# A hybrid attention and convolution block with experts: when VectorE multiplies the last modulation units of the first mixer, and how TensorE sums the queries' squares

## The chip, the cores and the metric

One core of one Trainium2 chip runs the whole program. The metric is the device time of one execution in microseconds, lower is better. The kernel before takes 876.28 us (median of 3 runs, 876.06 to 876.82).

## The reference, cut to what matters

256 tokens of width 1024 in float32 pass two layers. Each layer mixes (layer 0 by attention with low-rank queries and keys, layer 1 by a convolution) and then sends each token to two of 16 experts. All norms are modulated by a vector `mod_all` that comes from one conditioning vector `c` and a large weight matrix, 24 units of 1024x512 in the kernel.

```python
mod_all = jnp.einsum('bd,lde->lbe', jax.nn.silu(c), ada_w) + ada_b[:, None, :]
for i in range(DEPTH):                       # 2
    shift1, scale1, gate1, shift2, scale2, gate2 = jnp.split(mod_all[i][:, None, :], 6, axis=-1)
    h = rms_norm(x, norm1_g[i]) * (1 + scale1) + shift1
    y = mla_mixer(h, ...) if i % 2 == 0 else conformer_conv_mixer(h, ...)
    x = x + gate1 * y
    h = rms_norm(x, norm2_g[i]) * (1 + scale2) + shift2
    gates = route(h, router_w, router_bias)  # 2 of 16 experts
    x = x + gate2 * moe_ffn(h, gates, w_gate[i], w_up[i], w_down[i])

# in mla_mixer: 8 heads, a query or key is 128 + 64 (rope) wide
q = (c_q @ w_uq).reshape(b, s, N_HEADS, QK_HEAD_DIM)
q = rms_norm(q, qk_q_g)                      # over the 192 values of a head
k = rms_norm(k, qk_k_g)
# rope on the last 64, causal softmax over 256 keys, then @ w_o
```

## The kernel before, in words

Each engine runs its own list of instructions, written out by hand; semaphores tie them. Features lie on the partitions (8 blocks of 128), tokens on the free axis.

**Weights.** SyncE loads 2 MB units into 7 ring slots, in one fixed order (`unit_plan`), plus two extra slots while the experts run. It waits in order: a unit's DMA is issued when the unit that last held its slot has been used (`wait_released`). The last units of the first mixer are ada 12 and 13, wo 0, ada 14, wo 1, ada 15, 16 and 17. The first seven expert units take the slots of ada 13, ada 14, wo 0, ada 15, wo 1, ada 16, ada 17 in that order. An ada unit 4 to 15 is released by VectorE's `ada_part`, wo by `proj_done`. The extra slots wait for the gather of the tokens and for the slot weights (`wait_token_rows`).

**Modulation.** For units 4 to 15, `ada_products(a)` on VectorE (L1270, L1272) multiplies and adds the unit's eight 128x512 blocks into one of two accumulators (`ada_products`, `ada_partials`, by turns). `ada_sum(a)` on TensorE (L504) then sums it over the partitions in four matmuls with one column, and lets the accumulator be written again. Units 12 to 15 are the second group on VectorE; `ada_store(2)` adds their bias and is needed for the later norm.

**Queries.** `queries(i)` (L636) makes two blocks of 128 columns a call, 12 matmuls, in the order 4, 5 (the rope parts), 0, 1, 2, 3. ScalarE writes them out with a gain and squares them (L1079, L1080). The sums of squares per token and head go to PSUM bank 5 as [token, head]: `q_sum_of` (L686 rope, L690 heads) takes the squares as the stationary operand, with 8 or 1 moving columns. These small matmuls stand between the query matmuls, and the last four behind the first scores. ScalarE takes the root of 128x16 (L1040), VectorE the reciprocal (L1415) and the scale (L1417), and softmax starts.

**Attention.** Scores of three heads ahead (`attn_scores`, L707, L708), softmax in two parts on VectorE and ScalarE (L1424 to L1439, L1117), transposes (L716), values (L727, L728). VectorE does `softmax(h + 1)` before `normalise(h)`.

**Output projection.** `project(0, i, ...)` (L779) makes a quarter (two blocks, 16 matmuls). Before the fourth quarter, and between its two halves, TensorE turns the updated residual into token rows (L736) and adds the router's logits (L743, L752). `add_projected` on VectorE waits for each quarter and updates the residual (L1310). Products of unit 13 stand ahead of it, those of 14 ahead of the third and those of 15 ahead of the fifth residual update; on TensorE the sums of 13, 14 and 15 stand behind the first quarter, behind the second, and between the halves of the fourth.

Key sums of squares (`k_stats`, L649, L652) already use another form: a stationary selector of 32 columns whose column j is ones, four column groups of the array for heads g and g + 4, and all 256 tokens moving. The sums lie with heads on partitions.

## Time and profile before

| | before |
|---|---|
| median of 3 runs | 876.28 us |
| the profiled execution's own time | 876.71 us |
| its span | 874.9 us |
| TensorE busy | 755.0 us (86%) |
| VectorE busy | 334.5 us (38%) |
| ScalarE busy | 199.4 us (23%) |
| bytes moved by DMA | 284.25 MB, mean 325 GB/s |
| chain that ended last | TensorE 71%, DMA 21% |

The busy shares are averages over stages with different limits: the mixers are bound by TensorE and its waits, most of the first layer's experts by the weight stream. TensorE counts as busy at either of its two clocks. What the change is worth has to be read in the first mixer, which ends near 217 us, and in how what follows hangs on it.

### The profile page before, as it was taken

The numbers are of one execution on the slowest core, as the hardware profiler recorded it, in microseconds if no ns is written. First come the engines' busy times: TensorE is split into PE (matmuls) and PEld (weight loads), VectorE is DVE, ScalarE is ACT, GpSimd is POOL, SyncE is SP. The second block draws the span as 40 slices with busy tenths as digits, with TensorE's granted clock in tenths as the row PEclk, the third lists the DMA queues.
The fourth block names the chain that finished last, engine by engine and source line by source line (L and its number), as shares of the span: only waits on it lengthen the run. The fifth ranks groups of instructions, "written<-read, shape, count | busy, mean of one in ns | idle before, by whom it ended". The sixth has DMA issues, their size and how long they took to land.

```text
span 874.9 us, 25576 instructions
## 1 busy us (share of the span) xinstructions
PE 755.0 (86%) x11317; PEld 591.1 (68%) x11317; DVE 334.5 (38%) x918; ACT 199.4 (23%) x404; POOL 2.0 (0%) x17
## 2 busy tenths in 40 slices
PE   3899999979897998576998999999797899878775
PEld 3487796768565776354776788768585688656553
DVE  0379683633631221101223499931451122211112
ACT  2223113401422121010222554050242122111100
POOL 0000000000000000000000000000000000000000
PEclk9999996979899999979999899998899999998978
DMA  9999996046679999999999680085559997999995
GB/s 354 378 392 389 387 387 256 11 165 227 271 291 416 423 419 421 419 418 424 417 389 369 216 290 1 2 329 248 193 196 422 422 418 308 423 418 423 414 424 227
DMA packets 70671, 284.25 MB, mean 325 GB/s; under 512 B 3520, under 2 KB 11840, under 8 KB 62016
## 3 DMA queue, kind: packets, MB, share of 16 engines
q1 hardware_dynamic: 70592, 283.05, 82.1%
q8 instruction: 67, 1.10, 0.5%
q14 instruction: 12, 0.10, 0.0%
HBM read 281.99 MB, written 1.05 MB: 324 GB/s over the span
## 4 chain that ended last, share of the span: by engine, by line
PE 71%; DMA 21%; issue 3%; DVE 2%; SPq 2%; ACT 1%; DVEq 0%
PE ps L975 15%; PE ps L992 8%; DMA ring<-w_down 7%; PE ps L779 7%; DMA ring<-w_up 7%; PE ps L865 6%; PE ps L956 5%; DMA ring<-w_gate 4%; PE ps L636 4%; PE ps L563 3%; DMA ring<-w_dqkv 2%; PE ps L845 2%; PE ps L985 2%; PE ps L920 2%; PE ps L491 2%
## 5 line engine op out<-in xcount | busy, mean ns | idle before, releaser
L975 PE MATMUL ps<-ring,work 128*32 128x128 f32 x4992 | 166.6, 288 | 52.9 <-issue 22.5
L975 PEld LDWEIGHTS ps<-ring,work 128*32 128x32 f32 x4992 | 150.9, 116 | 70.3 <-issue 50.9
L1756 DVE TENSOR_TENSOR work<-ps,work 128x128 f32<-128x128 f32 x47 | 13.7, 292 | 226.3 <-PE ps L975 226.3
L1200 ACT ACTIVATE work<-ps 128x128 f32<-128x128 f32 x47 | 13.0, 277 | 366.9 <-PE ps L975 366.9
L992 PE MATMUL ps<-ring,work 128*32 128x256 f32 x992 | 64.2, 396 | 5.8 <-DMA ring<-w_down 4.0
L956 PE MATMUL ps<-work 32*128 32x256 f32 x816 | 63.2, 424 | 5.0 <-issue 2.0
L1200 ACT ACT_TABLE_LOAD x47 | 60.3, 1283 | 0.9
L1497 DVE SCALAR_TENSOR_TENSOR work<-work,vecs 128x256 f32<-128x256 f32 x142 | 59.5, 480 | 0.8
L865 PE MATMUL ps<-hT,ring 128*128 128x256 f32 x256 | 56.1, 380 | 0.0
L865 PEld LDWEIGHTS ps<-hT,ring 128*128 128x128 f32 x256 | 48.4, 190 | 8.7 <-issue 2.2
L992 PEld LDWEIGHTS ps<-ring,work 128*32 128x32 f32 x992 | 36.6, 114 | 23.6 <-DMA ring<-w_down 4.8
L956 PEld LDWEIGHTS ps<-work 32*128 32x128 f32 x816 | 39.6, 197 | 19.0 <-issue 14.9
L975 PE MATMUL ps<-expert_slots,work 128*32 128x128 f32 x1024 | 33.6, 282 | 5.2 <-issue 2.6
L992 PE MATMUL ps<-expert_slots,work 128*32 128x256 f32 x512 | 33.6, 390 | 4.9 <-DMA expert_slots<-w_down 3.1
L636 PE MATMUL ps<-work,ring 128*128 128x256 f32 x144 | 36.8, 403 | 0.0
L1766 DVE COPY work<-ps 128x256 f32<-128x256 f32 x47 | 20.0, 424 | 39.7 <-PE ps L992 39.7
L985 PE MATMUL ps<-consts,work 128*32 128x128 f32 x752 | 32.4, 288 | 3.1 <-issue 3.1
L975 PEld LDWEIGHTS ps<-expert_slots,work 128*32 128x32 f32 x1024 | 30.0, 114 | 6.7 <-DMA expert_slots<-w_up 3.5
L1758 DVE COPY work<-ps 128x128 f32<-128x128 f32 x47 | 13.7, 292 | 51.2 <-PE ps L981 51.2
L1760 DVE TENSOR_SCALAR work<-ps,work 128x256 f32<-128x256 f32 x47 | 22.8, 484 | 25.1 <-PE ps L985 25.1
L1272 DVE SCALAR_TENSOR_TENSOR ada_partials<-ring,silu_c_padded,ada_partials 128x512 f32<-128x512 f32 x42 | 31.6, 752 | 1.5
L1272 DVE SCALAR_TENSOR_TENSOR ada_products<-ring,silu_c_padded,ada_products 128x512 f32<-128x512 f32 x42 | 31.6, 752 | 1.5
(286 smaller groups left out, 905.2 us busy)
## 6 DMA issues: line engine op xcount, KB each, us to landing
ring<-w_gate SPq DMA_DIRECT2D x32, 2048.0 KB, 26.5
ring<-ada_w SPq DMA_DIRECT2D x24, 2048.0 KB, 16.4
ring<-w_up SPq DMA_DIRECT2D x22, 2048.0 KB, 27.4
ring<-w_down SPq DMA_DIRECT2D x22, 2048.0 KB, 29.0
expert_slots<-w_up SPq DMA_DIRECT2D x10, 2048.0 KB, 29.6
expert_slots<-w_down SPq DMA_DIRECT2D x10, 2048.0 KB, 30.9
ring<-pw SPq DMA_DIRECT2D x8, 1024.0 KB, 14.2
ring<-w_uq SPq DMA_DIRECT2D x3, 1536.0 KB, 18.5
```

Of the source, the lines that this page charges most:

```text
L563: ins = mm(PS[:, b, m * T:(m + 1) * T], w[:, k, c:c + P], hT[:, k, :], start=(k == 0), stop=(k == KD - 1))
L636: ins = mm(PS[:, b, a * T:(a + 1) * T], w[:, k, c:c + P], latT[:, k, :], start=(k == 0), stop=(k == KQ - 1))
L779: ins = mm(PS[:, i, m * T:(m + 1) * T], w[:, k, c:c + P], x[:, k, :], start=(k == 0), stop=(k == KD - 1))
L865: ins = mm(PS[:, n % 3, m * T:(m + 1) * T], w[:, k, c:c + P], hT[:, k, :], start=(k == 0), stop=(k == KD - 1))
L956: ins = mm(acc, ysb[r, j * P:(j + 1) * P], wpb[r, :], start=(start and j == 0), stop=(last and j == 1))
L975: ins = mm(PS[BLK * q:BLK * q + BLK, i, 0:P], hgb[:, k, :], w[:, k, q * P:(q + 1) * P], start=(k == 0), stop=(k == KD - 1))
L985: ins = mm(PS[BLK * q:BLK * q + BLK, 0, t * P:(t + 1) * P], wtb[:, t, :], ident, start=True, stop=True)
L992: ins = mm(PS[BLK * q:BLK * q + BLK, 3, 0:T], aT[:, k * BLK:(k + 1) * BLK], down[:, k, q * T:(q + 1) * T], start=(k == 0), stop=(k == KF - 1))
L1200: A(sg, PS[:, 0, 0:P], ACT.Silu).then_inc(silu_done[l], 1)
L1272: ins = v.scalar_tensor_tensor(out=acc[:], in0=w[:, k, :], scalar=sc[:, k, ADA_ROW0:ADA_ROW0 + 1], in1=acc[:], op0=ALU.mult, op1=ALU.add)
L1497: tick(v.scalar_tensor_tensor(out=cacc[:, c, :], in0=x, scalar=w, in1=cacc[:, c, :], op0=ALU.mult, op1=ALU.add))
L1760: v.tensor_scalar(wpb, PS[:, 0, 0:T], mask[:, bass.ds(j[0], 1)], None, ALU.mult).then_inc(wpb_ready[l], 1)
```

## The change

It has three parts.

1. `ada_products(13)` moves from behind the attention to ahead of the query scales, and `ada_products(14)` and `(15)` to directly behind the attention, ahead of all of `add_projected`. TensorE's `ada_sum(13)` moves to head 6, behind `ada_sum(12)`; 14 and 15 follow the first and second quarter.
2. The query sums take the form of the key sums. `q_rope_sums` (8 matmuls, with selectors `sel_q` for the upper or lower half of the partitions) follows the rotations, `q_head_sums(0)` follows `queries(2)` and `q_head_sums(1)` the first scores. No small matmuls stand between the query matmuls any more.
3. Since the sums now lie with heads on partitions, ScalarE takes the root of 128x256 and `q_turn_roots` transposes it in two pieces behind the second scores. VectorE's reciprocal reads the transposed roots from PSUM in two instructions. GpSimd sets `sel_q` with five memsets at the start.

```diff
-            def queries(i, sums=()):
+            def queries(i):
...
-                        if a or i == 2:
-                            for x in islice(sums, 1 + (i < 3)):
-                                q_sum_of(*x)
...
-            def q_sum_of(kind, i, t):
-
-                if kind == "rope":
-                    if i == t == 0:
-                        pe.wait_ge(bc_used, 4)
-                        pe.wait_ge(item_stored, 15)
-                    mm(PS[:, 5, t * HEADS:(t + 1) * HEADS], sq_rope[:, i, t * P:(t + 1) * P],
-                       con_("psel", HEADS, HEADS * i), start=(t == i == 0), stop=False)
-                else:
-                    pe.wait_ge(item_stored, 16 + i // 2)
-                    ins = mm(PS[:, 5, t * HEADS + i:t * HEADS + i + 1], sq[:, i, t * P:(t + 1) * P], ones[:, 0:1],
-                             start=False, stop=(i == HEADS - 1 and t == 1))
-                    if i == HEADS - 1 and t == 1:
-                        ins.then_inc(q_sum, 1)
...
+            def q_rope_sums():
+
+                pe.wait_ge(bc_used, 4)
+                pe.wait_ge(item_stored, 15)
+                pe.wait_ge(sel_heads, 11)
+                for j in range(2):
+                    for g in range(4):
+                        h = g + 4 * j
+                        mm(PS[BLK * g:BLK * g + BLK, 5, 0:T], sel_q[:, h % 2, j, :], sq_rope[:, h // 2, :], start=(j == 0),
+                           stop=False)
+
+            def q_head_sums(j):
+
+                pe.wait_ge(item_stored, 17 + 2 * j)
+                for g in range(4):
+                    ins = mm(PS[BLK * g:BLK * g + BLK, 5, 0:T], sel_k[:, j, :], sq[:, g + 4 * j, :], start=False,
+                             stop=(j == 1))
+                if j:
+                    ins.then_inc(q_sum, 1)
+
+            def q_turn_roots():
+
+                pe.wait_ge(q_root, 1)
+                for t in range(NT):
+                    ins = tr(PS[:, 5, T + t * P:T + (t + 1) * P], root[:, t * P:(t + 1) * P], ident)
+                ins.then_inc(q_turned, 1)
...
-                        if mx == 0:
-                            ada_sum(15)
...
-                queries(1, q_sums("rope", range(PAIRS)))
+                queries(1)
                 q_turns()
+                q_rope_sums()
                 ada_sum(10)
-                queries(2, q_sums("head", (0, 1, 2, 3)))
+                queries(2)
+                q_head_sums(0)
                 ada_sum(11)
-                queries(3, q_sums("head", (4, 5)))
+                queries(3)
                 for h in range(3):
                     attn_scores(h)
                     if h == 0:
-                        for x in q_sums("head", (6, 7)):
-                            q_sum_of(*x)
+                        q_head_sums(1)
+                    if h == 1:
+                        q_turn_roots()
...
                         ada_sum(12)
+                        ada_sum(13)
...
-                        ada_sum(13 + i)
+                        ada_sum(14 + i)
...
-                root_of(root[:, 0:NT * HEADS], PS[:, 5, 0:NT * HEADS], QK).then_inc(q_root, 1)
+                root_of(root[:, 0:T], PS[:, 5, 0:T], QK).then_inc(q_root, 1)
...
-                    if mx == 0 and k in (2, 4):
-                        ada_products(13 + k // 2)
...
-                dve.wait_ge(q_root, 1)
-                v.reciprocal(rstd[:, 0:NT * HEADS], root[:, 0:NT * HEADS]).then_inc(q_recip, 1)
+                dve.wait_ge(q_turned, 1)
+                roots = PS[:, 5, T:2 * T].rearrange("p (t g c) -> p t g c", t=NT, c=BLK)
+                scales = rstd[:, 0:NT * HEADS].rearrange("p (t j g) -> p t j g", t=NT, j=2)
+                for j in range(2):
+                    ins = v.reciprocal(scales[:, :, j, :], roots[:, :, :, j])
+                ins.then_inc(q_recip, 1)
...
                 ada_products(12)
+                ada_products(13)
                 query_scales()
...
-                ada_products(13)
+                ada_products(14)
+                ada_products(15)
                 add_projected(0, 0)
```

How the instructions now stand, at three places. Line numbers of the changed kernel are its own; its L505 is the sum of a unit (L504 before), L673 the rotations (L676), L713 and L714 the scores (L707, L708), L783 the projection (L779), L1284 and L1286 the products (L1270, L1272), L1324 the residual update (L1310).

TensorE, the query calls 2 and 3 around the sum of unit 11 (L504). Before:

```order
L690 MATMUL ps<-consts,work 128x1 x2
L636 MATMUL ps<-work,ring 128x256 x8
L504 MATMUL ps<-consts,ada_partials 128x1 x4
L636 MATMUL ps<-work,ring 128x256 x7
L690 MATMUL ps<-consts,work 128x1
L636 MATMUL ps<-work,ring 128x256
```

and now, from the query calls 0 and 1 on to the end of call 3:

```order
L636 MATMUL ps<-work,ring 128x256 x24
L673 MATMUL ps<-mixer_high,consts 128x256 x4
L685 MATMUL ps<-work,sel_query_rope 32x256 x8
L505 MATMUL ps<-consts,ada_products 128x1 x4
L636 MATMUL ps<-work,ring 128x256 x12
L692 MATMUL ps<-work,sel_head 32x256 x4
L505 MATMUL ps<-consts,ada_partials 128x1 x4
L636 MATMUL ps<-work,ring 128x256 x12
```

The small sums between the query matmuls (L690 here, L686 in query call 1) are gone; eight matmuls for the rope parts (L685) stand behind the rotations and four (L692) behind query call 2.

VectorE, from unit 12 to the first softmax. Before:

```order
L1270 TENSOR_SCALAR ada_products<-ring,silu_c_padded 128x512
L1272 SCALAR_TENSOR_TENSOR ada_products<-ring,silu_c_padded,ada_products 128x512 x7
L1415 RECIPROCAL rstd<-root 128x16
L1417 TENSOR_SCALAR mixer_high<-rstd 128x16
L1424 SCALAR_TENSOR_TENSOR work<-ps,mixer_high,consts 128x128
L1424 SCALAR_TENSOR_TENSOR work<-ps,mixer_high,consts 128x256
```

and now:

```order
L1284 TENSOR_SCALAR ada_products<-ring,silu_c_padded 128x512
L1286 SCALAR_TENSOR_TENSOR ada_products<-ring,silu_c_padded,ada_products 128x512 x7
L1284 TENSOR_SCALAR ada_partials<-ring,silu_c_padded 128x512
L1286 SCALAR_TENSOR_TENSOR ada_partials<-ring,silu_c_padded,ada_partials 128x512 x7
L1430 RECIPROCAL rstd<-ps 128x2x4 x2
L1433 TENSOR_SCALAR mixer_high<-rstd 128x16
L1440 SCALAR_TENSOR_TENSOR work<-ps,mixer_high,consts 128x128
```

Unit 13 (accumulator `ada_partials`) stands between unit 12 and the query scales, and the reciprocal is in two pieces and reads PSUM.

VectorE, from the end of the attention to the last residual updates. Before:

```order
L1310 SCALAR_TENSOR_TENSOR XT<-ps,mods,XT 128x256 x2
L1270 TENSOR_SCALAR ada_products<-ring,silu_c_padded 128x512
L1272 SCALAR_TENSOR_TENSOR ada_products<-ring,silu_c_padded,ada_products 128x512 x7
L1310 SCALAR_TENSOR_TENSOR XT<-ps,mods,XT 128x256 x2
L1270 TENSOR_SCALAR ada_partials<-ring,silu_c_padded 128x512
L1272 SCALAR_TENSOR_TENSOR ada_partials<-ring,silu_c_padded,ada_partials 128x512 x7
L1310 SCALAR_TENSOR_TENSOR XT<-ps,mods,XT 128x256 x2
L1250 TENSOR_TENSOR mods<-ps,vecs 128x16
L1310 SCALAR_TENSOR_TENSOR XT<-ps,mods,XT 128x256 x2
```

and now:

```order
L1284 TENSOR_SCALAR ada_products<-ring,silu_c_padded 128x512
L1286 SCALAR_TENSOR_TENSOR ada_products<-ring,silu_c_padded,ada_products 128x512 x7
L1284 TENSOR_SCALAR ada_partials<-ring,silu_c_padded 128x512
L1286 SCALAR_TENSOR_TENSOR ada_partials<-ring,silu_c_padded,ada_partials 128x512 x7
L1311 TENSOR_TENSOR work<-vecs,norm_gain 128x128
```

with the six residual updates together further down:

```order
L1321 MEMSET work 128x256
L1324 SCALAR_TENSOR_TENSOR XT<-ps,mods,XT 128x256 x6
L1264 TENSOR_TENSOR mods<-ps,vecs 128x16
L1324 SCALAR_TENSOR_TENSOR XT<-ps,mods,XT 128x256 x2
```

Units 14 and 15 (the rows with `ada_products` and `ada_partials` of L1270 and L1272) have left the places between the residual updates and stand ahead of the router's gains (L1311).

## Rows read from the trace of the kernel before

**Rows 1.** Windows: stretch, length, busy us (count) by engine, PEclk, DMA share, GB/s.

```profile
262.00:412.00 150.00, 113.86 (x2642) 89.14 (x2633) 25.63 (x81) 21.84 (x28) 0.00 (x0) 0.92 1.01 420
```

**Rows 2.** Timeline of SyncE's DMA issues: start, us, engine, line, operation.

```profile
245.69 0.33 SPq L458 DMA_DIRECT2D expert_slots<-w_up  x1
```

**Rows 3.** Timeline of TensorE, output projection: start, us; idle before and releaser behind.

```profile
170.26 7.07 PE L779 MATMUL ps<-hT,ring 128*128 128x256 f32 x32
177.16 0.95 PE L504 MATMUL ps<-consts,ada_partials 128*128 128x1 f32 x8
177.97 7.15 PE L779 MATMUL ps<-hT,ring 128*128 128x256 f32 x32
191.22 1.86 PE L504 MATMUL ps<-consts,ada_products 128*128 128x1 f32 x8 [6.09 <-DVE ada_products L1272]
192.95 9.54 PE L779 MATMUL ps<-hT,ring 128*128 128x256 f32 x32
202.32 1.04 PE L736 MATMUL ps<-consts,XT 128*128 128x128 f32 x8
...
206.91 3.70 PE L779 MATMUL ps<-hT,ring 128*128 128x256 f32 x16
```

**Rows 4.** Windows of 4 us, columns as in rows 1.

```profile
136.00:140.00 4.00, 4.00 (x23) 2.82 (x21) 0.43 (x3) 1.96 (x4) 0.00 (x0) 0.97 1.05 386
140.00:144.00 4.00, 4.00 (x9) 2.25 (x10) 3.17 (x12) 1.88 (x6) 0.00 (x0) 0.50 1.05 387
...
152.00:156.00 4.00, 4.00 (x20) 2.87 (x18) 1.62 (x6) 1.63 (x6) 0.00 (x0) 0.82 0.00 0
...
188.00:192.00 4.00, 0.78 (x4) 0.78 (x4) 3.81 (x7) 0.00 (x0) 0.00 (x0) 0.50 0.00 0
```

**Rows 5.** Timeline of VectorE, output projection.

```profile
168.09 5.48 DVE L1272 SCALAR_TENSOR_TENSOR ada_partials<-ring,silu_c_padded,ada_partials 128x512 f32<-128x512 f32 x7
...
185.17 0.49 DVE L1270 TENSOR_SCALAR ada_products<-ring,silu_c_padded 128x512 f32<-128x512 f32 x1 [5.73 <-PE ps L779]
```

**Rows 6.** Timeline of TensorE, attention: first scores, last sums, four heads' transposes.

```profile
136.12 0.38 PE L707 MATMUL ps<-work,mixer_high 128*128 128x128 f32 x2
...
138.10 1.05 PE L690 MATMUL ps<-consts,work 128*128 128x1 f32 x8
...
145.89 0.90 PE L716 MATMUL ps<-consts,work 128*128 128x128 f32 x3
...
151.61 0.85 PE L716 MATMUL ps<-consts,work 128*128 128x128 f32 x3
...
155.51 0.49 PE L716 MATMUL ps<-consts,work 128*128 128x128 f32 x3
...
158.58 0.49 PE L716 MATMUL ps<-consts,work 128*128 128x128 f32 x3
```

**Rows 7.** Timeline of VectorE, start of the softmax.

```profile
125.51 5.48 DVE L1272 SCALAR_TENSOR_TENSOR ada_products<-ring,silu_c_padded,ada_products 128x512 f32<-128x512 f32 x7
139.50 0.25 DVE L1415 RECIPROCAL rstd<-root 128x16 f32<-128x16 f32 x1 [8.51 <-ACT root L1040]
...
142.25 0.74 DVE L1424 SCALAR_TENSOR_TENSOR work<-ps,mixer_high,consts 128x128 f32<-128x128 f32 x2 [0.66 <-PE ps L708]
...
144.15 0.35 DVE L1439 TENSOR_SCALAR work<-work 128x256 f32<-128x256 f32 x1
```

**Rows 8.** DMA issues between 90 and 101 us: KB each, median us to landing.

```profile
ring<-ada_w SPq DMA_DIRECT2D x2, 2048.0 KB, 19.5
```

**Rows 9.** Timeline, all engines, key sums and their root.

```profile
88.24 1.07 PE L649 MATMUL ps<-work,sel_head 128*32 128x256 f32 x16
...
89.12 0.61 PE L652 MATMUL ps<-work,sel_rope 128*32 128x256 f32 x8
...
89.81 0.47 ACT L1040 ACTIVATE root<-ps,eps 128x256 f32<-128x256 f32 x1 [1.65 <-PE ps L652]
```

**Rows 10.** Timeline of TensorE, second layer, behind the third quarter.

```profile
608.73 6.40 PE L779 MATMUL ps<-work,ring 128*128 128x256 f32 x16
```

More of the change, by code:

```diff
@@ L25 @@
 from contextlib import ExitStack
-from itertools import islice
 import concourse.bass as bass
@@ L212, in build @@
         sel_k, sel_pe = sb("sel_head", [P, 2, BLK]), sb("sel_rope", [P, BLK])
+        sel_q = sb("sel_query_rope", [P, 2, 2, BLK])
         half_ident = sb("half_ident", [P, HALF])
@@ L306, in build @@
         k_sum, k_root, k_recip, bc_done, bc_used, sel_heads = sems("k_sum k_root k_recip bc_done bc_used sel_heads")
[L307 removed]
+        q_sum, q_root, q_turned, q_recip, rq_ready, q_rot, q_ready = sems(
+            "q_sum q_root q_turned q_recip rq_ready q_rot q_ready")
         s_done, s_masked, s_max, p_exp, p_ready, pt_done, pt_stored, o_done, oh_ready = sems(
@@ L621, in keys_values @@
                     ins.then_inc(item_done, 1)
-            def queries(i, sums=()):
-                sums = iter(sums)
+            def queries(i):
                 u, half = ("uq", i // 2), i % 2
@@ L678, in q_turns @@
                     ins.then_inc(q_rot, 1)
-            def q_sum_of(kind, i, t):
-                if kind == "rope":
-                    if i == t == 0:
-                        pe.wait_ge(bc_used, 4)
-                        pe.wait_ge(item_stored, 15)
-                    mm(PS[:, 5, t * HEADS:(t + 1) * HEADS], sq_rope[:, i, t * P:(t + 1) * P],
-                       con_("psel", HEADS, HEADS * i), start=(t == i == 0), stop=False)
-                else:
-                    pe.wait_ge(item_stored, 16 + i // 2)
-                    ins = mm(PS[:, 5, t * HEADS + i:t * HEADS + i + 1], sq[:, i, t * P:(t + 1) * P], ones[:, 0:1],
-                             start=False, stop=(i == HEADS - 1 and t == 1))
-                    if i == HEADS - 1 and t == 1:
-                        ins.then_inc(q_sum, 1)
-            def q_sums(kind, which):
-                return [(kind, i, t) for i in which for t in range(NT)]
+            def q_rope_sums():
[19 more added lines that the diff above has]
+                ins.then_inc(q_turned, 1)
             def attn_scores(h):
@@ L1218, in _ @@
                 nc.gpsimd.memset(sel_pe[0:ROPE, j:j + 1], 1.0).then_inc(sel_heads, 1)
+            nc.gpsimd.memset(sel_q[:], 0.0).then_inc(sel_heads, 1)
+            pool.wait_ge(sel_heads, 7)
+            for j in range(2):
+                for a in range(2):
+                    nc.gpsimd.memset(sel_q[ROPE * a:ROPE * a + ROPE, a, j, j:j + 1], 1.0).then_inc(sel_heads, 1)
+                    pool.wait_ge(sel_heads, 8 + 2 * j + a)
             pool.wait_ge(con_in, 16)
@@ L1413, in query_scales @@
             def query_scales():
-                dve.wait_ge(q_root, 1)
-                v.reciprocal(rstd[:, 0:NT * HEADS], root[:, 0:NT * HEADS]).then_inc(q_recip, 1)
+                dve.wait_ge(q_turned, 1)
+                roots = PS[:, 5, T:2 * T].rearrange("p (t g c) -> p t g c", t=NT, c=BLK)
+                scales = rstd[:, 0:NT * HEADS].rearrange("p (t j g) -> p t j g", t=NT, j=2)
+                for j in range(2):
+                    ins = v.reciprocal(scales[:, :, j, :], roots[:, :, :, j])
+                ins.then_inc(q_recip, 1)
                 dve.wait_ge(q_recip, 1)
```

1 line of the change is left out of this document (removed).

## The prediction

> **What bounds the kernel now.** I read the stretches first: whatever happens in the attention mixer reaches the end only if the experts behind it do not hide it. Between 262 and 412 us the weight stream sets the pace: DMA share 1.01 at 420 GB/s, with TensorE busy 114 of 150 us [rows 1]. A saving ahead of a stream that is the limit could be worth nothing. But the continuous stream only begins at 245.69 us, when SyncE may first write to the two extra slots, which wait for the gather and the slot weights of that same mixer [rows 2]. So what shortens the way to the gather moves the stream and all behind it by the same amount.
>
> Then I read TensorE's order of time in the output projection [rows 3]. The reader is to see one hole: 6.09 us before the sum of unit 14, released by VectorE, and slow work behind it. The sums take 1.86 us where the same eight took 0.95, and a quarter of the projection takes 9.54 us where the first took 7.07. The granted clock tells why: 0.50 in 188 to 192 us [rows 4], that is 1.2 in place of 2.4 GHz after the idle time. VectorE's rows [rows 5] show where the hole is from: unit 14 begins only at 185.17, after a wait of 5.73 us for TensorE itself, because its products are written between two residual updates. VectorE had ended unit 13 at 173.57 and had only small work since.
>
> Last, the start of the attention. The clock falls there too, from 0.97 to 0.50, though TensorE counts as busy throughout, and is back in 152 to 156 us [rows 4]. The heads' transposes come 5.72, 3.90 and then 3.07 us apart [rows 6]. VectorE idles 8.51 us ahead of the query scales [rows 7].
>
> **The change, part by part.** Durations are from the profiled execution: 876.71 us, of which 874.9 is span; its own time is 0.43 above the median of 876.28.
>
> *Units 14 and 15 ahead of the projection's waits.* VectorE does both right after the last head. One takes 5.97 us (0.49 and 5.48). In the times of before, 14 ends at 173.57 as 13 did, and 15 at about 179.5. TensorE asks for them at 177.16 and, with the sum of 15 now second, at 185.1. So 3.6 and 5.6 us of cover, and the hole of 6.09 goes. What came of the low clock goes with it: the sums step on in 0.81 rather than 1.73 us (starts 177.16 and 177.97 against 191.22 and 192.95), gain 0.92; the third quarter in 6.90 rather than 9.37 (170.26 to 177.16 against 192.95 to 202.32), gain 2.47. Together **9.5 us**. Queued behind the products on VectorE are the router's gains and the first residuals; nobody asks for them before the third quarter is over. After the hole nothing on TensorE waits for VectorE before the last two residuals, as now. On SyncE's in-order queue the two slots come free earlier, and with unit 13's own (now freed before the softmax) three expert transfers start sooner. The DMA share was 0.00 in 152 to 156 us [rows 4], so they meet nothing and I cost them at nothing; the saturated stream still begins with the gather.
>
> *Unit 13 ahead of the softmax.* 5.97 us more on VectorE. Unit 12 ends at 130.99 now [rows 7], so 13 ends by 137.0, or a little sooner, as the rotations ahead of both are asked for earlier. The scales can't come before 138.2 (below), so at least 1.2 us of cover are left and it costs nothing; were the cover gone it would cost at most its own 5.97. Its data is there: the DMA is issued before 101 us and takes 19.5 us to land [rows 8]. Its sum moves from behind the first quarter to head 6: 0.81 us leaves one place and enters another on the same path, net 0. (The sum of 12 there is hidden behind a copy; this one is not.)
>
> *Query sums in column groups.* Forty small matmuls leave the query products (16, 16 and 8; two per source line, as fp32). At 0.81 us for eight such [rows 3] they are worth 4.05 us. In their place come 16 for the rope parts and 8 for four heads, of the form of the key sums, 16 in 0.88 us (88.24 to 89.12) [rows 9]: 1.32 us. So the first scores start at 136.12 - 4.05 + 1.32 = 133.4. They take 1.98 us [rows 6], to 135.4. The last head sums add 0.44, ScalarE's root now covers 128x256 and takes 0.47 [rows 9] and ends near 136.4. TensorE is in the second scores until 137.8, then does the two transposes. Three transposes of a head take 0.49 us at full clock [rows 6], so I give two 0.4 and they are done by 138.2.
>
> The Trainium skill (TensorE: Matmul & The Clock Gate, "Part 4: PE-mode transpose") gives about 275 ns for a transpose in a kernel's context. By that the two would need 0.55 us and the sum would be smaller by 0.15; I go by the head's row.
>
> VectorE needs 0.50 us from its reciprocal to the first softmax [rows 7], and I add 0.25 for the second reciprocal: softmax at 138.95 rather than 140.00. From there to the end of the first normalisation it now takes 4.50 us, of which 0.66 is a wait for slow scores; without it 3.84, so 142.8, and the first transpose near 142.9 in place of 145.89: **3.0 us**. For this term the ends are 1.05 (only the earlier start of the softmax survives) and 6.1 (below).
>
> *What is late next.* TensorE is through with the third scores near 140.2 and then waits some 2.6 us for VectorE and ScalarE. That is a new hole, so I expect the clock to fall there, somewhat later than now, and the first two transposes to stand 5.72 and 3.90 us apart again.
>
> *The rest.* Five small memsets on GpSimd stand before its wait for the constants in the first microseconds, hidden there: 0. The sum: 9.5 + 3.0 = **12.5 us**, 864.2 for the profiled execution, 863.8 for the median.
>
> **The rivals.**
> - *The clock stays up through the attention.* The one-column sums go, and dense work takes their place. Against it stands the new hole. It would save 5.72 + 3.90 - 2 x 3.07 = 3.5 us less some 0.4 for the first head's fill: 3.1 more, 860.7. Chance 0.12. [...]
> - *The clock falls again in the projection.* Between the third and fourth quarters stand 4.6 us of transposes and 16-column matmuls (202.32 to 206.91) [rows 3]. In the same place of the second layer the following half quarter takes 6.40 us [rows 10] where it takes 3.70 here. So it can happen, by where those matmuls come to lie: +2.7, or 866.5. The second layer may lose its own such stretch by the same shift, which would pay it back. Chance 0.22.
> - *The front gains nothing.* The scales wait for the transposes or for unit 13 longer than I think, up to 3 us: 866.9. Chance 0.05.
> - *The stream absorbs it.* If the bytes rather than the gather fixed the end of the first experts, the gain would stay in the mixer: 876.3. The start of the extra slots [rows 2] speaks against it. Chance 0.04.
> - *Slower.* The new hole drops the clock and it does not come back before the projection ends. The four quarters would take about twice 6.9 us, +28, and the heads after the first two 5.72 rather than 3.07, +16: about 908. It decides against the change once the clock stays low some 25 us beyond the forecast, as each such microsecond costs about half of one. Against it: in the trace the low stretch of the attention ended by itself between two of the rows read, within 16 us, and dense projection work came back to full speed in a part of one quarter. Chance 0.02.
>
> **How the numbers follow.** The forecast has 0.55. Over it I take 863.8 as the time. The range reaches down to the first rival and somewhat below, 860.0, and up past the second and third, with an odd clock stretch elsewhere, 868.3. About 0.2% (1.75 us) is what a measurement can tell from no change. All cases but the last two are beyond it: faster 0.94, same 0.04, slower 0.02.
>
> **What would show it.** In the new profile: no VectorE-released wait of TensorE between the quarters; both sums there near 0.95 us; three quarters near 7.1; unit 13 ended before VectorE's reciprocals, which wait for TensorE's transposes; the softmax near 139 and the first head's transposes near 142.9; the first transfer into the extra slots near 233.2; the second half of the run unchanged but for its clock. It would be wrong if the extra slots' transfer came as early as that and the end did not, or if the hole reappeared before the third quarter, or if low clock took over the heads.

## The result, and the profile after

| | before | changed |
|---|---|---|
| median of 20 runs each | 879.38 us | 871.94 us |
| lowest to highest | 871.42 to 888.22 | 865.09 to 877.65 |
| ratio, 95% interval | | 0.9924 (0.9901 to 0.9947) |
| the profiled execution's own time | 876.71 us | 877.34 us |
| its span | 874.9 us | 875.5 us |
| first transfer into an extra slot | 245.69 us | 244.35 us |

The change is faster by 0.76%, about 6.7 us (7.4 by the two medians), where 12.5 were forecast, and 871.94 lies above the range. Ratios, here and below, compare only runs in the faster of two states in which executions come, so they can differ from the quotient of two medians. Two things are to be kept apart. Further runs of the kernel before spread over 17 us; the three known at first (876.06 to 876.82) lay in the lower half, and with 20 runs the median is 879.38. That is 3.1 us of the distance between 863.8 and 871.94. The rest, some 5 us, is a gain that was forecast and did not come. One profile says little by its total here: the profiled execution of the change is slower than the one of before, though the runs are faster. So I read stretches.

The part of this profile that the change touches starts 3.0 us late: the first query product stands at 92.69 us, where it stood at 89.67. Subtract 3.0 to compare times in the attention with those of before. Over all profiles below it starts at 89.67 to 92.64 in the five with the old query sums and at 89.81 to 92.86 in the thirteen with the new ones, so this is spread between executions and not the five memsets. It is also why the first transfer into an extra slot is only 1.3 us earlier.

TensorE in the changed kernel, in order of time: start, us, engine, line, and behind them the idle time before a row with its releaser.

```profile
141.29 0.44 PE L701 MATMUL ps<-consts,root 128*128 128x128 f32 x2
...
146.07 0.55 PE L722 MATMUL ps<-consts,work 128*128 128x128 f32 x3 [2.46 <-DVE work L1455]
...
150.93 0.84 PE L722 MATMUL ps<-consts,work 128*128 128x128 f32 x3
...
156.59 0.85 PE L722 MATMUL ps<-consts,work 128*128 128x128 f32 x3
...
162.26 0.85 PE L722 MATMUL ps<-consts,work 128*128 128x128 f32 x3
...
166.23 0.49 PE L722 MATMUL ps<-consts,work 128*128 128x128 f32 x3
...
172.27 1.03 PE L505 MATMUL ps<-consts,ada_partials 128*128 128x1 f32 x8
...
175.72 7.07 PE L783 MATMUL ps<-hT,ring 128*128 128x256 f32 x32
182.63 0.95 PE L505 MATMUL ps<-consts,ada_products 128*128 128x1 f32 x8
183.44 7.15 PE L783 MATMUL ps<-hT,ring 128*128 128x256 f32 x32
190.43 0.95 PE L505 MATMUL ps<-consts,ada_partials 128*128 128x1 f32 x8
191.24 7.15 PE L783 MATMUL ps<-hT,ring 128*128 128x256 f32 x32
...
201.12 2.78 PE L749 MATMUL ps<-work,XT 128*128 128x16 f32 x16
203.74 6.12 PE L783 MATMUL ps<-hT,ring 128*128 128x256 f32 x16
```

Against [rows 3]: the hole of 6.09 us is gone, both sums stand at 0.95 us (182.63 and 190.43), and three quarters take 7.07, 7.15 and 7.15. Against [rows 6]: the heads' transposes come 4.86, 5.66, 5.67 and 3.97 us apart where they had been 5.72, 3.90 and 3.07. Ahead of the first of them is the new wait, 2.46 us for VectorE, where I had worked out 2.6. The two transposes of the roots (141.29, float32) take 0.44 us where I had given them 0.4. The Trainium skill's figure for a bf16 transpose in a kernel's context (TensorE: Matmul & The Clock Gate, "Part 4: PE-mode transpose") would have made 0.55. And the half quarter at 203.74 takes 6.12 us instead of 3.70.

VectorE, same columns, against [rows 5, 7]:

```profile
133.33 5.48 DVE L1286 SCALAR_TENSOR_TENSOR ada_partials<-ring,silu_c_padded,ada_partials 128x512 f32<-128x512 f32 x7
141.76 0.28 DVE L1430 RECIPROCAL rstd<-ps 128x8 f32<-128x8 f32 x2 [2.96 <-PE ps L701]
...
142.28 0.74 DVE L1440 SCALAR_TENSOR_TENSOR work<-ps,mixer_high,consts 128x128 f32<-128x128 f32 x2
```

```profile
173.03 5.47 DVE L1286 SCALAR_TENSOR_TENSOR ada_products<-ring,silu_c_padded,ada_products 128x512 f32<-128x512 f32 x7
...
178.94 5.48 DVE L1286 SCALAR_TENSOR_TENSOR ada_partials<-ring,silu_c_padded,ada_partials 128x512 f32<-128x512 f32 x7
```

Unit 13 ends at 138.8 and VectorE then waits 2.96 us for the transposes of the roots (L701), so it had cover. The softmax starts 0.52 us behind the first reciprocal, both of which take 0.28 us together: I had allowed 0.75. Units 14 and 15 end at 178.5 and 184.4, well ahead of their sums. The granted clock, against [rows 4] (the column before the last two is PEclk):

```profile
140.00:144.00 4.00, 3.62 (x15) 1.95 (x14) 2.10 (x9) 1.20 (x2) 0.00 (x0) 1.00 1.05 387
144.00:148.00 4.00, 1.93 (x9) 1.38 (x9) 3.79 (x16) 2.82 (x12) 0.00 (x0) 0.90 1.08 424
152.00:156.00 4.00, 4.00 (x9) 2.26 (x9) 0.74 (x2) 1.44 (x6) 0.00 (x0) 0.50 0.00 0
160.00:164.00 4.00, 4.00 (x13) 2.90 (x12) 2.40 (x10) 0.86 (x3) 0.00 (x0) 0.50 0.00 0
164.00:168.00 4.00, 4.00 (x20) 2.53 (x18) 2.13 (x8) 2.02 (x9) 0.00 (x0) 0.96 0.00 0
...
204.00:208.00 4.00, 4.00 (x10) 3.19 (x11) 0.00 (x0) 0.00 (x0) 0.00 (x0) 0.50 0.00 0
```

The clock is still full in 140 to 144 us, and then low from about 147 to 164, through four heads, and again in the fourth quarter. Counted from the first query product, it fell 50 us behind it in the kernel before, in the scores, and falls 54.5 us behind it here, just after the first head's transposes have begun. SyncE's issues, against [rows 2]:

```profile
138.83 0.34 SPq L459 DMA_DIRECT2D ring<-w_gate  x1
178.54 0.34 SPq L459 DMA_DIRECT2D ring<-w_up  x1
...
244.35 0.33 SPq L459 DMA_DIRECT2D expert_slots<-w_up  x1
```

The first expert unit is issued at 138.83 us, as unit 13's slot is free before the softmax; the start of the extra slots, which the stream hangs on, was to be near 233.2 and is 244.35.

### The profile page after: what moved, and what is told of

The parts are those of the page before. It is cut to its first block, busy times and chain, and to the rows that moved or that the text cites. A ratio compares the mean times of both kernels' runs of the same rounds, so it can differ in the third digit from the quotient of the medians.

```text
span 875.5 us, 25555 instructions
## 1 busy us (share of the span) xinstructions
PE 754.7 (86%) x11303; PEld 588.4 (67%) x11303; DVE 334.3 (38%) x919; ACT 199.6 (23%) x404; POOL 2.6 (0%) x22
## 4 chain that ended last, share of the span: by engine, by line
PE 64%; DMA 27%; SPq 4%; DVE 2%; issue 2%; ACT 1%; DVEq 0%
PE ps L983 12%; DMA ring<-w_gate 10%; DMA ring<-w_down 7%; PE ps L783 7%; DMA ring<-w_up 7%; PE ps L873 6%; PE ps L1000 6%; PE ps L636 4%; PE ps L964 4%; PE ps L564 4%; SPq L459 3%; DMA ring<-w_dqkv 2%; PE ps L853 2%; PE ps L928 2%; PE ps L993 2%
## 5 line engine op out<-in xcount | busy, mean ns | idle before, releaser
L983 PEld LDWEIGHTS ps<-ring,work 128*32 128x32 f32 x4992 | 149.3, 116 | 73.5 <-issue 52.6
L873 PE MATMUL ps<-hT,ring 128*128 128x256 f32 x256 | 56.1, 380 | 0.0
L1000 PEld LDWEIGHTS ps<-ring,work 128*32 128x32 f32 x992 | 35.1, 113 | 26.1 <-DMA ring<-w_down 6.5
L983 PE MATMUL ps<-expert_slots,work 128*32 128x128 f32 x1024 | 35.6, 291 | 6.2 <-DMA expert_slots<-w_up 6.2
L636 PE MATMUL ps<-work,ring 128*128 128x256 f32 x144 | 34.0, 396 | 0.0
L564 PE MATMUL ps<-hT,ring 128*128 128x256 f32 x128 | 30.8, 406 | 1.7 <-DMA ring<-w_dqkv 1.7
L1286 DVE SCALAR_TENSOR_TENSOR ada_partials<-ring,silu_c_padded,ada_partials 128x512 f32<-128x512 f32 x42 | 31.6, 752 | 1.5
L1286 DVE SCALAR_TENSOR_TENSOR ada_products<-ring,silu_c_padded,ada_products 128x512 f32<-128x512 f32 x42 | 31.6, 752 | 1.5
## 6 DMA issues: line engine op xcount, KB each, us to landing
ring<-ada_w SPq DMA_DIRECT2D x24, 2048.0 KB, 16.2
expert_slots<-w_up SPq DMA_DIRECT2D x10, 2048.0 KB, 29.7
```

The lines of the kernel that those rows point to most:

```text
L564: ins = mm(PS[:, b, m * T:(m + 1) * T], w[:, k, c:c + P], hT[:, k, :], start=(k == 0), stop=(k == KD - 1))
L636: ins = mm(PS[:, b, a * T:(a + 1) * T], w[:, k, c:c + P], latT[:, k, :], start=(k == 0), stop=(k == KQ - 1))
L873: ins = mm(PS[:, n % 3, m * T:(m + 1) * T], w[:, k, c:c + P], hT[:, k, :], start=(k == 0), stop=(k == KD - 1))
L983: ins = mm(PS[BLK * q:BLK * q + BLK, i, 0:P], hgb[:, k, :], w[:, k, q * P:(q + 1) * P], start=(k == 0), stop=(k == KD - 1))
L1000: ins = mm(PS[BLK * q:BLK * q + BLK, 3, 0:T], aT[:, k * BLK:(k + 1) * BLK], down[:, k, q * T:(q + 1) * T], start=(k == 0), stop=(k == KF - 1))
L1286: ins = v.scalar_tensor_tensor(out=acc[:], in0=w[:, k, :], scalar=sc[:, k, ADA_ROW0:ADA_ROW0 + 1], in1=acc[:], op0=ALU.mult, op1=ALU.add)
```

## The experiments

Theories, named before the first of them: **A**, the savings are real, and part is lost to TensorE's clock behind the new wait; **B**, the weight stream behind the mixer takes part of any gain back. Later **C**, the query sums gain nothing in themselves, and **D**, the length of the low stretch is chance in both kernels.

Each profile was cut at the same places, by the rows of TensorE and SyncE as above: *front*, from the first query product (L636, first row; the code calls `queries(4)` first) to the first head's transposes; *heads*, from there to the projection; *projection*, to the end of its fourth quarter; *gather*, to the first issue into an extra slot; *rest*, to the end of the span. Microseconds:

| kernel (ratio of runs) | front | heads | projection | gather | sum | rest |
|---|---|---|---|---|---|---|
| before | 56.2 | 24.4 | 45.9 | 29.5 | 156.0 | 629.2 |
| d4_before_1 | 56.3 | 24.3 | 45.9 | 29.5 | 155.9 | 636.1 |
| d4_before_2 | 56.4 | 24.2 | 45.9 | 29.5 | 155.9 | 629.4 |
| changed (0.9924) | 53.4 | 29.7 | 38.9 | 29.8 | 151.7 | 631.2 |
| c2_change_again (0.9889) | 51.7 | 28.6 | 36.5 | 30.3 | 147.0 | 629.4 |
| e1_units_only (0.9878) | 56.3 | 25.9 | 36.5 | 30.3 | 149.0 | 629.5 |
| c2_units_again (0.9916) | 56.2 | 25.9 | 36.6 | 30.3 | 149.0 | 629.5 |
| e1_sums_only (1.0009) | 53.4 | 24.1 | 45.9 | 29.5 | 152.8 | 635.4 |
| d4_sums_1 | 53.4 | 24.1 | 47.4 | 29.8 | 154.7 | 630.9 |
| d4_sums_2 | 51.7 | 27.0 | 45.8 | 29.5 | 154.0 | 626.1 |
| c3_sums_fill (0.9986) | 53.4 | 20.9 | 47.2 | 30.5 | 152.0 | 633.2 |
| c3_sum13 (0.9954) | 51.7 | 27.0 | 39.7 | 29.7 | 148.2 | 628.6 |
| e1_fill (0.9860) | 55.2 | 21.8 | 37.2 | 29.7 | 144.0 | 631.4 |
| c2_fill_short (0.9824) | 53.4 | 21.8 | 37.2 | 29.8 | 142.2 | 627.9 |
| e1_scores3 (0.9856) | 53.4 | 23.7 | 37.2 | 29.7 | 144.1 | 631.1 |
| c2_router_mixed (0.9875) | 53.4 | 25.6 | 36.4 | 30.2 | 145.6 | 626.5 |
| c3_best (0.9815) | 53.4 | 21.0 | 36.4 | 29.5 | 140.2 | 629.2 |
| c3_useful (0.9829) | 51.7 | 19.7 | 36.4 | 29.5 | 137.3 | 625.8 |

**Each part alone.** `e1_units_only` is the kernel before with this:

```diff
-                        if mx == 0:
-                            ada_sum(15)
...
                     if h == 6:
                         ada_sum(12)
+                        ada_sum(13)
...
                     if i < 2:
-                        ada_sum(13 + i)
+                        ada_sum(14 + i)
...
-                    if mx == 0 and k in (2, 4):
-                        ada_products(13 + k // 2)
...
                 ada_products(12)
+                ada_products(13)
                 query_scales()
...
-                ada_products(13)
+                ada_products(14)
+                ada_products(15)
                 add_projected(0, 0)
```

> The kernel before with the three units moved as in the change (13 ahead of the query scales, 14 and 15 behind the last head, sums to match), query sums as before. Theory A (the hole of the projection is worth its 9.5 us; what is missing from the change is lost to TensorE's clock behind the new wait ahead of the first head's transposes): this kernel has no such wait, TensorE's third scores end as the first probabilities are ready, so it gains about 9 us on its own, more than the whole change with its 6.7 (ratio 0.9924). Theory B (the weight stream behind takes back a part of whatever the mixer gains): about 5 us, less than the whole change. In the profile both expect no wait of TensorE for VectorE between the quarters.

> The three moved units alone once more (same code as e1_units_only, 0.9878 with an interval of 0.0055 either way). Theory A: again 9 to 11 us faster than before, and not slower than the whole change beside it. Theory B: no more than the change, 5 to 7 us.

Measured 868.8 us against 878.5, ratio 0.9878 (0.9823 to 0.9933), and again, same code, 871.79 against 880.76, 0.9916 (0.9881 to 0.9950). The units alone give about what the whole change gives. Theory A had asked for about 9 us, more than the change, and the first run gave 10.7; for the repeat it asked for 9 to 11, and that gave 7.4, beside 9.8 for the change on the same chip. So it is not shown that the units alone gain more than the whole. Their projection takes 36.5 us, 9.4 less than before. Heads and gather are longer by 1.5 and 0.8. In the profile the clock is low where the projection begins:

```profile
169.85 0.95 PE L504 MATMUL ps<-consts,ada_products 128*128 128x1 f32 x8
170.66 1.03 PE L504 MATMUL ps<-consts,ada_partials 128*128 128x1 f32 x8
...
173.36 1.22 PE L727 MATMUL ps<-work 128*128 128x256 f32 x2 [0.58 <-ACT work L1123]
...
174.80 6.53 PE L777 MATMUL ps<-hT,ring 128*128 128x256 f32 x25
```

`e1_sums_only` is the changed kernel with this diff undone, so that only the query sums are new:

> The changed kernel with the three units back where they were; only the query sums in column groups, the roots' transposes and the split reciprocal. Theory A: the new wait of about 2.5 us ahead of the first transposes is there, the heads run longer at the low clock; the 3 us gained ahead of it are spent: within 2 us of the kernel before, either side. Theory B: 1.5 to 3 us faster.

879.94 against 878.5, ratio 1.0009 (0.9965 to 1.0054): no gain that can be told, though its front is 2.8 us shorter. The interval leaves room for 3.1 us. The new wait stands in it:

```profile
143.20 0.63 PE L722 MATMUL ps<-consts,work 128*128 128x128 f32 x3 [2.46 <-DVE work L1458]
```

**The wait filled.** `e1_fill` and `c2_fill_short` put matmuls whose product nobody reads between the third scores and the first transposes. The first:

```diff
+                pe.wait_ge(q_ready, 2)
+                for i in range(5):
+                    mm(PS[:, 6, :].rearrange("p (a t) -> p a t", t=T), con_("rot"), qr[:, 0:2, :], start=True, stop=True)
                 for h in range(HEADS):
                     attn_turn(h)
```

and the second with `PS[:, 6, 0:T]` and `qr[:, 0, :]`, half as many columns.

> The changed kernel, with five matmuls of 512 columns (about 2.2 us at full clock, their product is overwritten and never read) between the third scores and the first head's transposes, where TensorE waits 2.46 us for VectorE. Theory A: the clock no longer falls there or comes back sooner; head periods near 3.07 us for most heads; 3 to 5 us faster than the change, 10 to 12 faster than before. Theory B (and any in which the wait does not matter): no faster than the change, 6 to 7 us faster than before.

> The changed kernel with five matmuls of 256 columns whose product is never read, about 2.2 us in all, in the wait ahead of the first transposes (e1_fill used twice as much, 4.39 us, and paid 2 us of delay for it). Theory A: no delay now, the clock stays up: 12 to 15 us faster than before, 6 to 8 over the change. If only a stretch as long as in e1_fill keeps the clock up: as the change.

`e1_fill`: 865.6 against 878.5, ratio 0.9860 (0.9805 to 0.9915). Its matmuls took 4.39 us to the start of the transposes, twice what I had worked out, and held these back by 1.9 us; its ratio lies below the change's 0.9924 all the same, though the two intervals overlap a little. `c2_fill_short`: 863.34 against 880.76, ratio 0.9824 (0.9774 to 0.9873), an interval wholly below that of the change's twenty runs (0.9901 to 0.9947). Beside the change's six runs on the same chip (0.9889, 0.9834 to 0.9943) the intervals overlap. The rows, of `e1_fill` and then of `c2_fill_short`:

```profile
140.79 4.56 PE L831 MATMUL ps<-mixer_high,consts 128*128 128x512 f32 x10
145.18 0.49 PE L722 MATMUL ps<-consts,work 128*128 128x128 f32 x3
```

```profile
143.50 2.43 PE L831 MATMUL ps<-mixer_high,consts 128*128 128x256 f32 x10
146.03 0.55 PE L722 MATMUL ps<-consts,work 128*128 128x128 f32 x3
...
149.16 0.49 PE L722 MATMUL ps<-consts,work 128*128 128x128 f32 x3
...
152.23 0.49 PE L722 MATMUL ps<-consts,work 128*128 128x128 f32 x3
...
155.30 0.49 PE L722 MATMUL ps<-consts,work 128*128 128x128 f32 x3
```

```profile
144.00:148.00 4.00, 3.89 (x19) 2.74 (x19) 3.79 (x16) 2.81 (x12) 0.00 (x0) 1.00 1.09 430
152.00:156.00 4.00, 4.00 (x24) 2.92 (x22) 3.03 (x11) 1.81 (x7) 0.00 (x0) 1.00 0.00 0
```

In `c2_fill_short` the transposes are 3.13 and 3.07 us apart from the first head on, and the clock is 1.00 in 144 to 148 and in 152 to 156 us, where the changed kernel has 0.90 and 0.50. In all four profiles with the wait filled by unread work, heads take 21 to 22 us and the clock does not fall in them, against 24 to 30 in the seven that have the wait, where it falls in every one. The filling removes the wait and adds dense work at once, so it does not tell which of the two keeps the clock up.

**The wait filled with useful work.** `e1_scores3`:

```diff
+                attn_scores(3)
                 for h in range(HEADS):
                     attn_turn(h)
-                    if h + 3 < HEADS:
-                        attn_scores(h + 3)
+                    if h + 4 < HEADS:
+                        attn_scores(h + 4)
```

> The changed kernel with the fourth head's scores ahead of the first head's transposes (scores run four heads ahead, all else the same): 2.2 us of work that is needed anyway fills the wait. Theory A: 2.2 us from the work and 3 to 5 from the clock: 12 to 14 us faster than before. Theory B: 2 us at most over the change, about 8.5 faster than before.

865.44 against 878.5, ratio 0.9856 (0.9801 to 0.9910). The wait shrinks to 0.37 us. The clock still fell there in its profile: the first transposes stand 5.66 and 3.65 us apart, the third pair 3.07.

```profile
143.38 0.84 PE L722 MATMUL ps<-consts,work 128*128 128x128 f32 x3 [0.37 <-DVE work L1456]
...
149.04 0.85 PE L722 MATMUL ps<-consts,work 128*128 128x128 f32 x3
...
152.69 0.49 PE L722 MATMUL ps<-consts,work 128*128 128x128 f32 x3
```

So a wait of 2.46 us is not needed for the fall. In the kernel before, too, it fell in the scores, with no wait at all.

**The change again.** No edit.

> The change itself once more, on the same chip and beside the same runs of before as the three others. Both theories: ratio near 0.992 (6 to 7 us faster), the wait of 2.46 us ahead of the first transposes, and a low stretch of the clock behind it whose length differs from profile to profile.

869.18 against 880.76, ratio 0.9889 (0.9834 to 0.9943): 9.8 us, where 6 to 7 were expected, with an interval that holds the 0.9924. The projection's beginning shows what both profiles of the units alone had shown:

```profile
167.14 0.95 PE L505 MATMUL ps<-consts,ada_products 128*128 128x1 f32 x8
167.95 1.03 PE L505 MATMUL ps<-consts,ada_partials 128*128 128x1 f32 x8
...
170.65 1.22 PE L733 MATMUL ps<-work 128*128 128x256 f32 x2 [0.58 <-ACT work L1132]
...
172.09 8.00 PE L783 MATMUL ps<-hT,ring 128*128 128x256 f32 x32
```

Two sums of one column stand close together between short attention work, and then the values of the last head take 1.22 us instead of 0.70 and the first quarter 8.00 instead of 7.07.

**The third sum elsewhere.** `c3_sum13` is the change with

```diff
                     if h == 6:
                         ada_sum(12)
-                        ada_sum(13)
...
-                    if i < 2:
-                        ada_sum(14 + i)
+                    if i < 3:
+                        ada_sum(13 + i)
```

> The change, with the sums of units 13, 14, 15 behind the first, second and third quarter, so that only one sum stands at head 6. Two of three profiles with both sums at head 6 and the new place of unit 13 show the clock low for 3.4 us at the start of the projection (first quarter 8.0 in place of 7.07 us). If the second sum does that: about 1 us faster than the change, too little to tell by time, but no low stretch between the last heads and the projection, and a first quarter near 7.07. Theory B: as the change.

871.34 against 877.84, ratio 0.9954 (0.9923 to 0.9986). The first quarter is at 7.07 us and no low stretch precedes it, as expected:

```profile
171.41 7.07 PE L783 MATMUL ps<-hT,ring 128*128 128x256 f32 x32
```

The time shows nothing of it: its interval overlaps both of the change and lies rather higher.

**The router's small matmuls.** `c2_router_mixed` puts them between the product matmuls of the fourth quarter, in both layers. The `yield` makes `shift_logits` stop after each of its eight steps:

```diff
+                    yield
...
-                    shift_logits(mx)
-                    for k in range(4):
-                        logits(k)
+                between = shift_logits(mx) if i == 3 else iter(())
...
+                        if i == 3 and m == 0:
+                            next(between)
+                        if i == 3 and m == 1 and k < 4:
+                            if k == 0:
+                                next(between, None)
+                            logits(k)
                         ins = mm(PS[:, i, m * T:(m + 1) * T], w[:, k, c:c + P], x[:, k, :], start=(k == 0),
```

> The changed kernel with the router's 16-column matmuls put between the product matmuls of the fourth quarter, in both layers, in place of ahead of it (same work, same count). If those small matmuls lower the clock of the fourth quarter (it fell there in the profile of the change in both layers, 6.12 and over 6 us for a half in place of 3.70), this saves about 3 us a layer where it fell: 3 to 5 us over the change on the mean. If not, as the change, 6 to 7 us faster than before.

867.82 against 880.76, ratio 0.9875 (0.9827 to 0.9922): by time not to be told from the change beside it. In the profiles: projection 36.4 us in all three kernels that have it. In those without it and without the hole it took 36.5 or 36.6 three times and 37.2 to 39.7 in the five where the clock fell again in the fourth quarter. Those five have the shorter gather, 29.7 to 29.8 us against 30.2 to 30.3 in the three and in this one, so a part of what the fourth quarter gains is given back behind it; only in `c3_best` and `c3_useful` below is the gather 29.5 as well.

**The sums with the wait filled.** `c3_sums_fill` is `e1_sums_only` with the lines of `c2_fill_short`.

> Only the query sums changed (as e1_sums_only, which came out at 1.0009), with the short stretch of unread matmuls (2.2 us) in the wait ahead of the first transposes. Theory A (the front's 2.8 us are gained and spent again at the low clock behind the wait): 5 to 8 us faster than before. Theory C (the query sums gain nothing in themselves, and the short stretch only helps together with the moved units): within 2 us of before.

875.31 against 877.84, ratio 0.9986 (0.9947 to 1.0025). This missed theory A's number and fits C's, with an interval that leaves room for 4.7 us. Its profile shows both: the heads take 20.9 us, so TensorE comes to the projection 6 us earlier than before counted from the first query product, but the projection takes 1.3 and the gather 1.0 us more than before, as the clock is low in other places.

**All repairs.** `c3_best` joins the short stretch, the mixed router and the third sum elsewhere; `c3_useful` has the fourth scores early instead of unread work.

> The change with all three repairs: the short unread stretch ahead of the first transposes, the router's small matmuls between the product matmuls, the third sum away from head 6. Theory A: 17 to 20 us faster than before. If the repairs overlap or only shift the low stretches: as c2_fill_short (0.9824).

> The same without unread work: scores four heads ahead in place of the unread stretch, with the router's small matmuls mixed in and the third sum moved. Theory A: 14 to 17 us faster than before, as scores3 gave 0.9856 and its clock still fell once at the first transposes.

860.72 against 877.84, ratio 0.9815 (0.9774 to 0.9855), and 860.69, ratio 0.9829 (0.9786 to 0.9872). Both intervals lie below that of the change's twenty runs. Neither can be told from `c2_fill_short` (0.9824), so the time does not show that the mixed router and the moved sum add anything to the filled wait. `c3_best` gave 16.2 us where theory A asked for 17 to 20, `c3_useful` 15.0 where it asked for 14 to 17. The second does only work that is needed and is the version to keep:

```profile
144.56 0.55 PE L722 MATMUL ps<-consts,work 128*128 128x128 f32 x3 [0.37 <-DVE work L1460]
...
147.69 0.49 PE L722 MATMUL ps<-consts,work 128*128 128x128 f32 x3
...
150.76 0.49 PE L722 MATMUL ps<-consts,work 128*128 128x128 f32 x3
```

```profile
144.00:148.00 4.00, 3.63 (x19) 2.48 (x19) 3.83 (x15) 2.35 (x9) 0.00 (x0) 1.00 1.10 437
148.00:164.00 16.00, 14.26 (x78) 10.50 (x77) 12.24 (x44) 9.69 (x34) 0.00 (x0) 1.00 0.17 69
164.00:180.00 16.00, 16.00 (x84) 14.32 (x84) 11.29 (x24) 1.87 (x3) 0.00 (x0) 1.00 0.36 132
180.00:202.00 22.00, 21.21 (x132) 19.17 (x132) 2.92 (x8) 2.11 (x8) 0.00 (x0) 1.00 0.54 200
```

In this profile TensorE runs at full clock from the scores to the end of the projection. Its code up to the end of head 5 is that of `e1_scores3`, where the clock fell at the first head; needed work in the wait kept it up in one profile of two.

**How much is chance.** Two profiles each of the kernel before and of the sums alone, one execution each: 883.86 and 878.86 us before, 878.93 and 874.72 with the sums.

> The kernel before, for its profile: how long it takes from the first query product to the first head's transposes (56.2 us in three profiles with these sums) and from there to the projection (24.4 before, 25.9 twice with the units moved). Theory A: the second stretch 24 to 26 us; theory D (its length is chance in both kernels alike): anywhere in 21 to 30.

> Only the query sums changed, for its profile. Both: 53.4 us (or 51.7 where the clock does not fall in the first query products) to the first transposes. Theory A: from there to the projection 26 us or more on the mean of the profiles with the wait; theory D: the same mean as in the kernel before.

> The kernel before once more, for the same two stretches. Theory A: heads to projection in 24 to 26 us again; theory D: anywhere in 21 to 30.

> The query sums alone once more, for the same two stretches. Theory A: the mean from the first transposes to the projection is above that of the kernel before; theory D: it is the same.

The kernel before repeats itself: 155.9, 155.9 and 156.0 us from the first query product to the extra slots, heads 24.2 to 24.4. The sums alone: heads 24.1, 24.1 and 27.0, sum 152.8 to 154.7, 2.1 us less than before on the mean. Their heads take 25.1 us on the mean, 0.8 more than before, and 26.6 over all seven profiles with the wait, where theory A asked for 26 or more. So D is wrong for the kernel before, and A holds in part: behind the new wait the heads are sometimes as before and sometimes up to 5 us longer.

## Why the prediction was wrong, point by point

- **What bounds the kernel, and that the gain is passed on: right.** The first issue into an extra slot lies anywhere from 230.2 to 247.6 us in these 18 profiles; the rest behind it takes 625.8 to 636.1 us and is no longer where the mixer was shorter. Theory B is out. The first expert transfers, issued earlier, did no harm that the rest shows. The rest's own spread of 10 us hides a gain of a few us in any single run.
- **The hole and what came of its low clock, 9.5 us: right.** Projection 45.9 us before, 36.5 or 36.6 in three profiles with the units moved. That is 9.5 for the hole and 0.8 for the sum of 13, which leaves, less 0.9 that the first quarter then loses.
- **The front, up to the first head's transposes, 3.0 us: right in size.** 56.2 to 53.4, 2.8 us. The wait of 2.46 us was foreseen at 2.6. Of the terms, the sums in column groups came out dearer, 1.00 and 0.57 us for 0.88 and 0.44, and the reciprocals cheaper. Where the clock does not fall in the first query products it is 51.7, which no profile with the old sums showed.
- **"I expect the clock to fall there ... and the first two transposes to stand 5.72 and 3.90 us apart again": the step that failed.** I saw the new wait and let it cost nothing beyond the old low stretch. Transposes stood 4.86, 5.66, 5.67 and 3.97 us apart in the changed kernel and heads took 29.7 and 28.6 us, with 25.2 forecast (24.4 and the sum of 13): 3.9 too many on the mean of the two. Before, the low stretch lasted 13.6 us and 6.1 of them passed ahead of the first head's transposes (139.8 to 153.4, read in windows of 1 us). In the change it lasts 17.1 us and starts behind them (147.2 to 164.3). The term for this was nothing, and its size is not steady: of the seven profiles with the wait, three show the heads' transposes 5.45 to 5.72 and 3.60 to 3.86 us apart, about as forecast, and four are longer. Unread work in the wait takes the stretch away in four profiles of four, and heads then take 21 to 22 us; this shows that the low clock is what the heads lost. The Trainium skill (TensorE: Matmul & The Clock Gate, "HAM oscillation") tells of a clock that falls to half rate in waits for DMA between bursts of matmuls, longer waits than this one. Here less was enough, and the measurement decides: the clock was 1.00 up to a wait of 2.46 us and 0.50 behind it, and in `e1_scores3` it fell behind one of 0.37.
- **"0.81 us leaves one place and enters another, net 0": too small.** At head 6 it stands beside the sum of 12, and in four of the eight profiles with both there it was followed by a low clock into the first quarter, 0.9 us there and 0.5 before it. Moving it mended the rows; the time did not show a gain. The gather, priced at nothing, took 0.3 and 0.8 us more in the two profiles of the change.
- **The rival with the fourth quarter (0.22): it came true in the profile of the change**, 6.12 us for a half, and not in that of its repeat. So it happens in a part of the executions, and on the mean costs a part of its 2.7 us. (The third rival's time should read 866.8, not 866.9.)
- **The baseline.** I took three runs within 0.76 us for the kernel's spread and 0.2% for what can be told. Twenty runs spread over 2%, and their median is 3.1 us higher.

In the two profiles of the change the stretch from the first query product to the extra slots shrank by 4.3 and 9.0 us, 6.7 on the mean, in line with 6.7 measured. Worked out for the first: front -2.8, heads +5.3, projection -7.1, gather +0.3. Of the 5.8 us by which the two fall short of 12.5 on the mean, the heads are 3.9, the projection 2.0 (low clock in the first quarter of one and around the fourth of the other) and the gather 0.5, while the front gave 0.7 more than forecast. Two profiles are few for such shares.

Open stays whether the wait itself or the small matmuls around it bring the clock down, why the low stretch is long in one execution and short in the next of the same kernel, and why the filled wait brought 5.8 us by medians on the whole change (869.18 to 863.34) and little on the sums alone; with ratios uncertain by 0.4 to 0.55% each the two may not differ.

## What to carry to other kernels

Work taken out from ahead of a chain of short dependent steps leaves TensorE waiting at its start, and what the clock then costs in the steps behind can be more than was gained (here heads +5.3 us against a front of -2.8 in one profile): fill the new wait in the same edit, with needed work if there is any, and read in several profiles whether the clock stays up. Where TensorE waits for products that need only an accumulator, put them in front of the waiting engine's other waits, not between them. Judge such an edit by stretches cut at the same rows in several profiles, since the whole run's spread is larger than the edit.

## What the runs showed of the hardware

- The clock fell to 0.5 also where TensorE counts as busy throughout: in the kernel before at 140 to 142 us behind one-column sums and scores, in three of three profiles, and in both of the units alone. With the sums in column groups it stayed at 1.00 through the scores in all thirteen profiles, and fell within 1.2 us of the start of the first head's transposes in eight of them, seven with a wait of 2.46 us there and one with 0.37.
- At the low clock a head's period is 5.66 us, at the full one 3.07, and in the heads behind the wait it came back only in the second to the fourth of them. One stretch of 2.43 us of unread matmuls kept it up through all eight, in three profiles of three.
- Five matmuls of 512 columns in fp32 took 4.56 us by their row and five of 256 took 2.43, so the time of these ten instructions (two a matmul) went nearly with their columns.
- Sixteen matmul instructions of 256 columns in four column groups took 0.88 us from start to start in the key sums and 1.00 in the changed kernel's rope sums (122.63 to 123.63); eight took 0.57, twice (129.90 to 130.47 and 138.63 to 139.20).
